# Interleaving the long and the short matmuls of the feature units in a two-block transformer step

## The chip, the core and the metric

The kernel runs on one core of a Trainium2 chip. TensorE (PE) does the matrix products; each product is a weight load (LDWEIGHTS, shown as PEld), which puts the stationary operand into the array, and a MATMUL, which streams the moving operand through it into a bank of PSUM. ScalarE (ACT) and VectorE (DVE) do the elementwise work, SyncE (SP) issues the loads from HBM. The metric is the device time of one execution in microseconds (us). Before the change it was 2745.22 us, the median of three runs between 2745.03 and 2745.55.

## The reference

All arrays are float32, one sequence of 256 tokens, width 2048. The computation is two transformer blocks in a row. Cut to the products:

```python
# first block
h = rms_norm(x);  x = x + sliding_window_attention(h, w_qkv, ...) @ w_o
h = rms_norm(x);  x = x + (silu(h @ w_gate) * (h @ w_up)) @ w_down          # width 5632
# second block
h = rms_norm(x);  proj = h @ w_in                                           # q, k, v, r, gates, pool input
x = x + (g1 * (gated_linear_attention(...) @ wb1) + g2 * (multiscale_pool(...) @ wb2)) @ w_out
h = rms_norm(x);  m = rms_norm(mem)
x = x + cross_attention(h @ w_cq, m @ w_ckv) @ w_co
h = rms_norm(x);  u = conv(h @ w_up_2)                                      # 2 x 5632 columns
x = x + (silu(u_gate) * u_val) @ w_down_2
return rms_norm(x)
```

Nearly all the work is the products of 256 rows of activations with weight matrices, some 480 MB of weights that are each read once.

## The kernel before, in words

**Units.** The weights are cut into 920 units of 256 x 512 (two blocks of 128 rows, `j` = 0 and 1, by 512 columns), in the order in which `weight_units` writes them. SP loads unit `u` into one of five `raw` buffers. ACT makes its high part `whi` in the reduced type fp32r (L861), DVE the low part `wlo` = raw - whi (L1278), both in one of four buffers. The activations stand in SBUF in the same two parts, as `X[..][:, k, 0, :]` (high) and `X[..][:, k, 1, :]` (low), 256 tokens each. A product is then three terms, high by high, low by high and high by low; low by low is dropped.

**Two kinds of units.** A rows unit (`rows_unit`, L427 to L437, 488 of the 920) keeps tokens as rows of the result: the activations are stationary, the weights move, and each of its 12 matmuls has 512 moving columns. Three in a row (L434, L435, L436) go to the same PSUM bank. A feature unit (`feature_unit`, L439 to L451, 432 of the 920: gate and up projections of both feed-forward parts, q and k of the linear attention, and the q and k projections of the cross attention) keeps features as rows: the weights are stationary, in four blocks `f` of 128 columns, and the activations move. It has 16 matmuls, eight long and eight short:

- A long one (L445) has a block of `whi` stationary and the high and the low part of the activations side by side as 512 moving columns, into a whole PSUM bank: columns 0 to 255 collect high by high, columns 256 to 511 collect low by high.
- A short one (L450) has a block of `wlo` stationary and only the high part as 256 moving columns, into columns 0 to 255 of the same bank.

The four blocks `f` have a bank each (`w.banks[f]`). Before the change a unit issues its eight long matmuls (for both `j`) and then its eight short ones.

**What orders the work.** Every engine's program is written out by hand as a loop over the unit number `u`, and engines wait for one another by semaphores. PE waits once per unit for `s.lo`, that is for `wlo` of the unit, ahead of its first matmul (L846), and counts `s.unit` once, at the last matmul of a unit (L451). ACT may write `whi` of unit `u` once PE has finished unit `u - 4`, and runs up to three units ahead of PE (`split_until`, L345). When eight units have been added up in four banks, ACT and DVE evacuate them tile by tile while PE fills four other banks.

**A second place with such a pair.** The gate of the linear attention has a narrow weight of 16 columns. Its products (`gates_narrow` of PE, L544 to L550) run over `k` from 0 to 15 and issue for each `k` a matmul with `wah` and 512 moving columns (L548), and one with `wal` and 256 moving columns (L549), all into one bank (bank 3).

Of the kernel before, what the change touches and what calls it, by code (L numbers as in the profile page):

```python
# [14 lines left out]
P = 128  # L15
# [195 lines left out]
def build(nc, d):  # L211
# [11 lines left out]
    space, X = {}, {}  # L223
# [194 lines left out]
    def tensor():  # L418
# [20 lines left out]
        def feature_unit(u, w):  # L439
            i = u % NSPL  # L440
            for j in range(2):
                both = X[w.x][:, w.xk + j, :, :]
                for f in range(4):
                    b, c = w.banks[f], slice(f * P, (f + 1) * P)
                    pe.matmul(ps[:, b, :], whi[:, i, j, c], both, start=w.begin and j == 0, stop=False)  # L445
            for j in range(2):
                high = X[w.x][:, w.xk + j, 0, :]
                for f in range(4):
                    b, c = w.banks[f], slice(f * P, (f + 1) * P)
                    end = pe.matmul(ps[:, b, 0:256], wlo[:, i, j, c], high, start=False, stop=w.end and j == 1)  # L450
            end.then_inc(s.unit, 1)  # L451

# [351 lines left out]
        for u, w in enumerate(UNITS):  # L804
# [42 lines left out]
            if w.kind == "rows":  # L847
                rows_unit(u, w)
            else:
                feature_unit(u, w)  # L850
# [1045 lines left out]
```

## Time and profile before

| what | value |
|---|---|
| median of three runs | 2745.22 us |
| the profiled execution, its own time | 2745.03 us |
| span of its trace, first to last instruction | 2743.7 us |
| PE busy | 2714.3 us (99%) |
| PE weight loads busy | 2298.2 us (84%) |
| DVE busy | 1685.0 us (61%) |
| ACT busy | 1371.8 us (50%) |
| mean granted TensorE clock | 0.997 |

The span runs from the first to the last instruction; 1.3 us of the execution's time lie around it. PE busy is the share of the span in which at least one matmul is shown as running. Matmuls are pipelined: one is shown for some 390 ns, while the next starts some 230 ns after it. So what a matmul costs is not its own duration but the distance from its start to the start of the next one, which the timeline shows.

### The profile page before, as it was taken

What the parts mean: (1) busy time and instruction counts of PE and PEld (TensorE: products, weight loads), DVE (VectorE), ACT (ScalarE), POOL (GpSimd) and SP (SyncE); (2) the same over time, 40 slices, a digit from 0 to 9 for tenths busy, and PEclk for the clock granted to TensorE, in tenths of its full rate; (3) what the DMA queues carried; (4) which work ended last, traced back from release to release, by engine and by line L of the source; (5) the groups of instructions that cost most, each with busy time, mean ns of one, the idle gap of its engine ahead of it and who ended that gap; (6) DMA issues with size and microseconds to landing.
All of it is one profiled execution on the core that took longest, in us unless ns stands there. A gap on an engine that the chain in (4) does not pass through costs nothing.

```text
span 2743.7 us, 34702 instructions
## 1 busy us (share of the span) xinstructions
PE 2714.3 (99%) x13940; PEld 2298.2 (84%) x13940; DVE 1685.0 (61%) x2438; ACT 1371.8 (50%) x2040; POOL 0.2 (0%) x4
## 2 busy tenths in 40 slices
PE   9999999999999999999999999999999999999998
PEld 7667888888888888888888888888888888888886
DVE  6676566556655664565555655544568756775675
ACT  6665544444434455445444644444455535553554
POOL 0000000000000000000000000000000000000000
PEclk9999999999999999999999999999999999999999
DMA  7334666666666667768696566554566566656654
GB/s 234 112 96 145 185 188 189 193 185 191 187 198 187 182 191 189 170 147 178 188 192 219 172 187 187 190 153 151 183 181 207 184 203 179 199 182 202 187 184 146
DMA packets 256995, 495.54 MB, mean 181 GB/s; under 512 B 17202, under 2 KB 18482, under 8 KB 256323
## 3 DMA queue, kind: packets, MB, share of 16 engines
q1 hardware_dynamic: 256834, 493.33, 61.4%
q8 instruction: 110, 1.80, 0.3%
q14 instruction: 51, 0.41, 0.0%
HBM read 491.17 MB, written 2.10 MB: 180 GB/s over the span
## 4 chain that ended last, share of the span: by engine, by line
PE 97%; ACT 2%; DVE 1%; DMA 0%; issue 0%; SPq 0%; ACTq 0%
PE ps L445 29%; PE ps L434 16%; PE ps L436 16%; PE ps L435 16%; PE ps L450 15%; PE ps L424 1%; PE ps L516 1%; PE ps L619 1%; PE ps L680 1%; PE ps L661 1%; PE ps L536 0%; ACT sS L950 0%; ACT whi L861 0%; DMA raw<-in_attn_w_qkv 0%; PE ps L585 0%; DVE wlo L1278 0%
## 5 line engine op out<-in xcount | busy, mean ns | idle before, releaser
L861 ACT CAST whi<-raw 128x1024 fp32r<-128x1024 f32 x920 | 967.1, 1052 | 1234.0 <-PE ps L436 633.7
L1278 DVE TENSOR_TENSOR wlo<-raw,whi 128x1024 fp32r<-128x1024 f32 x920 | 1121.8, 1222 | 675.8 <-ACT whi L861 674.8
L445 PE MATMUL ps<-XA,whi 128*128 128x512 f32 x1792 | 449.1, 392 | 0.0
L445 PE MATMUL ps<-XC,whi 128*128 128x512 f32 x1664 | 416.9, 392 | 0.0
L434 PE MATMUL ps<-whi,XB 128*128 128x512 f32 x960 | 377.1, 393 | 0.0
L436 PE MATMUL ps<-whi,XB 128*128 128x512 f32 x960 | 374.2, 390 | 0.0
L435 PE MATMUL ps<-wlo,XB 128*128 128x512 f32 x960 | 374.2, 390 | 0.0
L445 PEld LDWEIGHTS ps<-XA,whi 128*128 128x128 f32 x1792 | 322.6, 189 | 57.9
L445 PEld LDWEIGHTS ps<-XC,whi 128*128 128x128 f32 x1664 | 299.5, 189 | 53.7
L434 PE MATMUL ps<-whi,XA 128*128 128x512 f32 x736 | 293.2, 398 | 0.3 <-DVE wlo L1278 0.3
L436 PE MATMUL ps<-whi,XA 128*128 128x512 f32 x736 | 287.9, 391 | 0.0
L435 PE MATMUL ps<-wlo,XA 128*128 128x512 f32 x736 | 287.6, 391 | 0.0
L450 PEld LDWEIGHTS ps<-XA,wlo 128*128 128x128 f32 x1792 | 244.5, 190 | 17.5
L450 PE MATMUL ps<-XA,wlo 128*128 128x256 f32 x1792 | 249.9, 282 | 0.0
L450 PEld LDWEIGHTS ps<-XC,wlo 128*128 128x128 f32 x1664 | 227.0, 190 | 16.2
L450 PE MATMUL ps<-XC,wlo 128*128 128x256 f32 x1664 | 232.0, 282 | 0.0
L434 PEld LDWEIGHTS ps<-whi,XB 128*128 128x128 f32 x960 | 180.6, 188 | 39.1 <-issue 2.5
L436 PEld LDWEIGHTS ps<-whi,XB 128*128 128x128 f32 x960 | 180.5, 188 | 37.8
L435 PEld LDWEIGHTS ps<-wlo,XB 128*128 128x128 f32 x960 | 180.6, 188 | 36.6
L434 PEld LDWEIGHTS ps<-whi,XA 128*128 128x128 f32 x736 | 139.0, 189 | 32.2 <-issue 4.5
L436 PEld LDWEIGHTS ps<-whi,XA 128*128 128x128 f32 x736 | 138.8, 189 | 29.6
L435 PEld LDWEIGHTS ps<-wlo,XA 128*128 128x128 f32 x736 | 139.0, 189 | 27.6
(225 smaller groups left out, 1894.2 us busy)
## 6 DMA issues: line engine op xcount, KB each, us to landing
raw<-in_w_up SPq DMA_DIRECT2D x176, 512.0 KB, 3.8
raw<-in_w_in SPq DMA_DIRECT2D x128, 512.0 KB, 4.9
raw<-in_ffn_w_gate SPq DMA_DIRECT2D x88, 512.0 KB, 3.8
raw<-in_ffn_w_up SPq DMA_DIRECT2D x88, 512.0 KB, 3.8
raw<-in_ffn_w_down SPq DMA_DIRECT2D x88, 512.0 KB, 4.0
raw<-in_w_down SPq DMA_DIRECT2D x88, 512.0 KB, 3.7
raw<-in_w_ckv SPq DMA_DIRECT2D x64, 512.0 KB, 4.0
raw<-in_attn_w_qkv SPq DMA_DIRECT2D x40, 512.0 KB, 4.2
```

Source lines behind the costliest of these rows:

```text
L424: t = pe.transpose(ps[:, bank, c0 + i * P:c0 + (i + 1) * P], src, ident)
L434: pe.matmul(o, xh, whi[:, i, j, :], start=w.begin and j == 0, stop=False)
L435: pe.matmul(o, xh, wlo[:, i, j, :], start=False, stop=False)
L436: end = pe.matmul(o, xl, whi[:, i, j, :], start=False, stop=w.end and j == 1)
L445: pe.matmul(ps[:, b, :], whi[:, i, j, c], both, start=w.begin and j == 0, stop=False)
L450: end = pe.matmul(ps[:, b, 0:256], wlo[:, i, j, c], high, start=False, stop=w.end and j == 1)
L516: e = pe.matmul(ps[:, b, m * nk:(m + 1) * nk], qT[c % 2][:, h, qb * P:(qb + 1) * P], kT[:, c, 0:nk], start=False, stop=m == len(heads) - 1)
L619: e = pe.matmul(o, left[:, h, t * P:(t + 1) * P], r, start=True, stop=True)
L661: e = pe.matmul(ps[:, 2, t * 256:(t + 1) * 256], qcT[:, 4 * h + j, t * P:(t + 1) * P], kmT[:, 4 * h + j, :], start=j == 0, stop=j == 3)
L680: e = pe.matmul(ps[:, j // 2, (j % 2) * 256:(j % 2) * 256 + 256], vm[:, m, h * 512 + j * P:h * 512 + (j + 1) * P], cpT[h % 2][:, m, :], st ...
L861: act.copy(whi[:, u % NSPL, :, :], raw[:, u % NRAW, :, :]).then_inc(s.hi, 1)
L1278: dve.tensor_tensor(wlo[:, u % NSPL, :, :], raw[:, u % NRAW, :, :], whi[:, u % NSPL, :, :].bitcast(F), ALU.subtract).then_inc(s.lo, 1)
```

## The change

`feature_unit` issues the short matmul of a block right behind the long one of the same block, in one loop over `j` and `f`, in place of a second pair of loops behind the first. Count, operands and shapes of the matmuls stay, and so do the semaphores: the one wait at the start of a unit and the one count at its last matmul, which is in both versions the short one of `j` = 1, `f` = 3.

```diff
         def feature_unit(u, w):
             i = u % NSPL
             for j in range(2):
                 both = X[w.x][:, w.xk + j, :, :]
+                high = X[w.x][:, w.xk + j, 0, :]
                 for f in range(4):
                     b, c = w.banks[f], slice(f * P, (f + 1) * P)
                     pe.matmul(ps[:, b, :], whi[:, i, j, c], both, start=w.begin and j == 0, stop=False)
-            for j in range(2):
-                high = X[w.x][:, w.xk + j, 0, :]
-                for f in range(4):
-                    b, c = w.banks[f], slice(f * P, (f + 1) * P)
                     end = pe.matmul(ps[:, b, 0:256], wlo[:, i, j, c], high, start=False, stop=w.end and j == 1)
             end.then_inc(s.unit, 1)
```

With three lines fewer, L445 becomes L446 and L450 becomes L447. The order of PE at the first feature unit (the first unit of the gate projection; `ps` is PSUM, `XB` the operand of the rows unit before it, `XA` that of the feature unit; L424 are transposes that follow). Before:

```order
L434 MATMUL ps<-whi,XB 128x512
L435 MATMUL ps<-wlo,XB 128x512
L436 MATMUL ps<-whi,XB 128x512
L445 MATMUL ps<-XA,whi 128x512 x8
L450 MATMUL ps<-XA,wlo 128x256 x8
L424 MATMUL ps<-spk,x 128x128 x8
L445 MATMUL ps<-XA,whi 128x512 x8
```

And with the change, the same place up to the second pair of the unit:

```order
L435 MATMUL ps<-wlo,XB 128x512
L436 MATMUL ps<-whi,XB 128x512
L446 MATMUL ps<-XA,whi 128x512
L447 MATMUL ps<-XA,wlo 128x256
L446 MATMUL ps<-XA,whi 128x512
L447 MATMUL ps<-XA,wlo 128x256
```

One run of eight long and one run of eight short matmuls have become eight pairs. The other place is the end of the first group of feature units, where the rows units of the down projection begin (`XB` is their operand). Before:

```order
L445 MATMUL ps<-XA,whi 128x512 x8
L450 MATMUL ps<-XA,wlo 128x256 x8
L434 MATMUL ps<-whi,XB 128x512
L435 MATMUL ps<-wlo,XB 128x512
L436 MATMUL ps<-whi,XB 128x512
```

And with the change:

```order
L446 MATMUL ps<-XA,whi 128x512
L447 MATMUL ps<-XA,wlo 128x256
L434 MATMUL ps<-whi,XB 128x512
L435 MATMUL ps<-wlo,XB 128x512
L436 MATMUL ps<-whi,XB 128x512
```

The rows unit now stands behind one short matmul in place of eight; there are eight such places in the program. No instruction moves from one unit to another, and DVE, ACT and SP issue the same instructions in the same order.

## Rows read from the trace of the kernel before

**Rows 1.** Cores: the span and the mean granted TensorE clock.

```profile
core 0: 2743.7 us, clock 0.997
```

**Rows 2.** The page, part 1: busy time, share of the span and instructions of engines.

```profile
PE 2714.3 (99%) x13940; PEld 2298.2 (84%) x13940; DVE 1685.0 (61%) x2438; ACT 1371.8 (50%) x2040; POOL 0.2 (0%) x4
```

**Rows 3.** Groups of instructions: busy us, mean ns of one, idle before them.

```profile
L445 PE MATMUL ps<-XA,whi 128*128 128x512 f32 x1792 | 449.1, 392 | 0.0
L445 PE MATMUL ps<-XC,whi 128*128 128x512 f32 x1664 | 416.9, 392 | 0.0
...
L450 PE MATMUL ps<-XA,wlo 128*128 128x256 f32 x1792 | 249.9, 282 | 0.0
...
L450 PE MATMUL ps<-XC,wlo 128*128 128x256 f32 x1664 | 232.0, 282 | 0.0
```

**Rows 4.** Waits of PE: us in total, times, longest.

```profile
PE ps L536 <- DVE XB L1474: 10.1, 6, 2.5
PE ps L424 <- DMA x<-in_x: 6.4, 2, 5.4
```

**Rows 5.** Timeline of PE, rows unit into feature units: start us, us shown.

```profile
563.33 0.39 PE L436 MATMUL ps<-whi,XB 128*128 128x512 f32 x1
563.56 1.98 PE L445 MATMUL ps<-XA,whi 128*128 128x512 f32 x8
565.37 1.11 PE L450 MATMUL ps<-XA,wlo 128*128 128x256 f32 x8
566.32 2.00 PE L445 MATMUL ps<-XA,whi 128*128 128x512 f32 x8
568.16 1.11 PE L450 MATMUL ps<-XA,wlo 128*128 128x256 f32 x8
569.12 2.00 PE L445 MATMUL ps<-XA,whi 128*128 128x512 f32 x8
...
580.29 2.00 PE L445 MATMUL ps<-XA,whi 128*128 128x512 f32 x8
```

**Rows 6.** Timeline of PE, the narrow gate products, from their second matmul on.

```profile
1043.93 0.28 PE L549 MATMUL ps<-XA,wal 128*16 128x256 f32 x1
1044.04 0.39 PE L548 MATMUL ps<-XA,wah 128*16 128x512 f32 x1
1044.27 0.28 PE L549 MATMUL ps<-XA,wal 128*16 128x256 f32 x1
...
1048.91 0.39 PE L548 MATMUL ps<-XA,wah 128*16 128x512 f32 x1
1049.13 0.27 PE L549 MATMUL ps<-XA,wal 128*16 128x256 f32 x1
1049.25 0.40 PE L434 MATMUL ps<-whi,XA 128*128 128x512 f32 x1
1049.48 0.39 PE L435 MATMUL ps<-wlo,XA 128*128 128x512 f32 x1
```

**Rows 7.** Timeline in windows of 0.02 us: the third and fifth long matmul.

```profile
566.79 0.39 PE L445 MATMUL ps<-XA,whi 128*128 128x512 f32 x1
...
567.25 0.39 PE L445 MATMUL ps<-XA,whi 128*128 128x512 f32 x1
```

**Rows 8.** The same in windows of 0.01 us: third and fifth short matmul first.

```profile
568.39 0.40 PE L450 MATMUL ps<-XA,wlo 128*128 128x256 f32 x2
...
568.63 0.40 PE L450 MATMUL ps<-XA,wlo 128*128 128x256 f32 x2
```

**Rows 9.** Weight loads: of the narrow gate (min/median/max ns), of L445 (busy, mean ns).

```profile
L548 PEld LDWEIGHTS ps<-XA,wah x16: 93/95/98, 1043.6 to 1048.8; 128*16 128x16 f32 x16
...
L445 PEld LDWEIGHTS ps<-XA,whi 128*128 128x128 f32 x1792 | 322.6, 189 | 57.9
```

**Rows 10.** Timeline of ACT and DVE in one feature unit: idle before in brackets.

```profile
404.12 1.05 ACT L861 CAST whi<-raw 128x1024 fp32r<-128x1024 f32 x1 [1.74 <-PE ps L450]
405.20 1.23 DVE L1278 TENSOR_TENSOR wlo<-raw,whi 128x1024 fp32r<-128x1024 f32 x1 [1.57 <-ACT whi L861]
```

## The prediction, made before the changed kernel was run

> **What bounds the kernel now.** I read the clock first: the one core ran at a mean of 0.997 of full speed, so almost all of the span is at the upper of TensorE's two levels, 2.4 GHz, and no clock is left to win [rows 1]. Then the page's busy times: PE is busy for 2714.3 of 2743.7 us, 99% [rows 2]. That alone does not say that PE is the limit, since it might be waiting inside those matmuls. So I read the groups: the long matmuls of the feature units are 1792 + 1664 = 3456, the short ones as many, eight of each in 432 units, and no idle time stands ahead of any of them [rows 3]. What PE waits for at all is elsewhere, 10.1 us in the attention and 6.4 us for the first loads [rows 4]. The producers have room: in a feature unit ACT had stood idle for 1.74 us before its cast and DVE for 1.57 us before its subtraction [rows 10]. So PE's own pace sets the time of a feature unit, and the only question is how that pace depends on the order of long and short matmuls. The last view is therefore the timeline, read by starts. The reader is to see there that five feature units take 580.29 - 566.32 = 13.97 us, 2.794 us each, or 0.3493 us for one long and one short matmul [rows 5]. All 432 units together are 1207 us of the span.
>
> **What the pace is made of.** The first feature unit behind a rows unit takes 565.37 - 563.56 = 1.81 us for its eight long matmuls, 0.226 us each. The next unit, whose long run stands behind a run of short ones, takes 568.16 - 566.32 = 1.84 us [rows 5]. Going from short to long thus costs 0.03 us, once per unit. Where in the run it lies can be seen too: the first two long ones take 566.79 - 566.32 = 0.47 us, 0.235 each, the first four 0.93, and the last four 568.16 - 567.25 = 0.91 us, the pace of the undisturbed run [rows 5, 7]. So the toll sits on the first few long matmuls and then fades. Going from long to short gives a little back: the first two short ones take 568.39 - 568.16 = 0.23 us, the next two 0.24 and the last four 569.12 - 568.63 = 0.49, about 0.12 each [rows 5, 8].
>
> **The change part by part.** It removes and adds no instruction. In each unit it turns one switch of each kind into eight.
>
> - *The switches.* If each switch to a long one cost what it costs now, eight tolls would come. But a toll that follows a run of eight short matmuls need not be that which follows a single short one. The trace has one stretch with exactly the new order: the narrow gate products alternate 512 and 256 moving columns in the same types, into one bank [rows 6]. From the first to the last L549 are 15 pairs in 1049.13 - 1043.93 = 5.20 us, 0.3467 us a pair. That is less than the 0.3493 of a pair in the separated order: the long ones there stand at 0.23, the short ones at 0.11 to 0.12 (1043.93, 1044.04, 1044.27). And the first matmul behind the last short one takes 1049.48 - 1049.25 = 0.23 us, without a run of tolls. With that pace a unit takes 8 x 0.3467 = 2.773 us, and the change gives 3456 x (0.3493 - 0.3467) = 8.9 us. Since the starts are rounded to 0.01 us, 15 pairs leave 0.0007 us a pair open, 2.3 us in all.
>
> - *The weight load.* One thing in the gate stage is smaller: its stationary operand has 16 columns, and its load shows 95 ns against 189 ns for the 128 columns here [rows 9]. In the separated order the load for a long matmul lies beside another long one (0.23 us) in seven cases of eight; in the new order it always lies beside a short one, which covers only 0.12 us. If the cover is too short, the price is that of the short run, where loads of 128 columns lie beside short matmuls all the time: 0.12 us for each short one [rows 8], with the long one still at the 0.23 of the gate stage (0.3467 less a short one of 0.11 to 0.12). Then the pair is 0.350 and the change costs 3456 x 0.0007 = 2 us. From below the bound is that no toll is paid at all, 0.226 + 0.115 (the first two short ones of a run, 0.23) = 0.341, a gain of 28 us. From above it is that every long one pays what the first two of a run pay and the short ones stay at 0.12, 0.355 a pair, a loss of 20 us. I take the gate stage's pace, because it is the nearest row in order and kind, and I take 8 of its 8.9 us, since the wider load can only add. The Trainium skill bears on this doubt (TensorE: Matmul & The Clock Gate, section LDWEIGHTS): the time of a load goes by its columns, columns / 1.2 ns. The trace agrees, 112 columns more are 94 ns more. By that rule a load of 128 columns is an estimated 107 ns, hardly less than a short matmul lasts, so the cover would be just used up and the sum would be the 2 us of loss above in place of the 8 us of gain.
>
> - *The ends of the runs.* At eight places a rows unit follows the last feature unit, and now stands behind one short matmul in place of eight. A toll is 0.03 us, so these are worth at most 8 x 0.03 = 0.2 us, and count for nothing.
>
> - *The same bank twice in a row.* A short matmul now adds to columns that the long one just ahead of it wrote; before, another four to eight matmuls lay between. I cost this at nothing. Rows units send three in a row to one bank and still go on 563.56 - 563.33 = 0.23 us later [rows 5], and all matmuls of the gate stage go to one bank [rows 6].
>
> - *Waits and buffers.* PE still waits for `wlo` once, ahead of the unit, and counts once, behind its last matmul. So no instruction has a new wait, and nothing queues behind one. Evacuations and casts start at the unit's end as before; units shorter by 0.02 us leave them over 1.5 us of slack [rows 10]. Cost: nothing.
>
> The sum, against the profiled execution (2743.7 us of span, 1.3 around it, 2745.0 in all; the median of the runs is 0.2 above): 2745 - 8 = 2737 us.
>
> **The rivals.**
>
> - *The load takes the cover's place (no change).* The pair goes at 0.350, and 2 us are lost: 2747 us. For it speaks the load's width [rows 9]; against it, that the first two short ones of a run already take 0.115 each with loads of 128 columns [rows 8]. [...]
> - *Every long matmul starts late (slower).* Behind each short matmul the long one pays the 0.235 us of the first two of a run, and with one long matmul between two short ones it never recovers; the short ones stay at 0.12. The pair is 0.355, and 20 us are lost: 2765 us. This decides as soon as a pair takes more than 0.3493 + 5.5/3456 = 0.351 us. For it speaks that today's toll does need about four long ones to fade [rows 7]; against it, that in the gate stage it is not seen.
> - *The toll vanishes (much faster).* If it takes a run of several short ones to build the toll up, single ones pay none: 0.341 a pair and 2717 us. Against it: the gate stage, which alternates and does not go that fast.
>
> **How the numbers follow.** A measurement of this kernel can tell about 0.2%, 5.5 us, from no change. I give the forecast 0.54, and about a fifth of that (0.10) to gains under 5.5 us; the vanishing toll 0.08; the load rival and the skill's rule together 0.23; the late starts 0.15. So faster is 0.44 + 0.08 = 0.52, no change 0.10 + 0.23 = 0.33, slower 0.15. The forecast's own range is 2733 to 2741 us. The range for 8 in 10 goes from 2727, which leaves out the larger half of the vanishing toll, to 2750, which takes in the load rival and leaves out most of the late starts.
>
> **What would show it.** In the timeline of the changed kernel the starts of two neighbouring long matmuls tell the pair: 0.347 us for the forecast, 0.350 for the load, 0.355 and more for late starts, 0.341 without toll. A feature unit would take 2.77 us from start to start in place of 2.79, and rows units would stay at 0.226 us a matmul. The waits of PE should be those of before; a wait of feature units for `wlo`, or idle time ahead of them, would show that the producers mattered after all. The prediction is wrong if the pair with 128 stationary columns differs from that with 16, or if adding to one bank twice in a row shows as longer starts of the long ones.

## The result, and the profile after

The changed kernel is slower by 0.5%: 2759.51 us median (2757.53 to 2760.39, six runs) against 2745.34 us (2745.03 to 2745.55, six runs), a ratio of 1.0051 with a 95% interval of 1.0041 to 1.0060. That is 14 us the other way from the forecast of 2737 us, and outside its range.

First the views that answer to those of before: the cores (span and granted clock), the page's busy times, and the groups of long (L446) and short (L447) matmuls.

```profile
core 0: 2757.5 us, clock 0.998
...
PE 2728.0 (99%) x13940; PEld 2295.1 (83%) x13940; DVE 1686.0 (61%) x2438; ACT 1374.0 (50%) x2040; POOL 0.2 (0%) x4
...
L446 PE MATMUL ps<-XA,whi 128*128 128x512 f32 x1792 | 633.4, 399 | 0.0
L446 PE MATMUL ps<-XC,whi 128*128 128x512 f32 x1664 | 588.4, 399 | 0.0
L447 PE MATMUL ps<-XA,wlo 128*128 128x256 f32 x1792 | 502.9, 281 | 0.0
L447 PE MATMUL ps<-XC,wlo 128*128 128x256 f32 x1664 | 467.3, 281 | 0.0
...
PE ps L533 <- DVE XB L1471: 10.1, 6, 2.6
PE ps L424 <- DMA x<-in_x: 6.6, 2, 5.5
```

Nothing that usually explains a loss has changed. The mean clock is 0.998 against 0.997 [rows 1], the count of matmuls is the same [rows 2], there is still no idle time ahead of a feature unit's matmul [rows 3], and the waits are those of before [rows 4]. The producers have no less room, as these two rows of the timeline (from another unit; idle before in brackets) show beside [rows 10]:

```profile
577.42 1.05 ACT L858 CAST whi<-raw 128x1024 fp32r<-128x1024 f32 x1 [1.77 <-PE ps L447]
578.51 1.23 DVE L1275 TENSOR_TENSOR wlo<-raw,whi 128x1024 fp32r<-128x1024 f32 x1 [1.59 <-ACT whi L858]
```

The busy time of a group misleads here: L446 and L447 show more of it than L445 and L450 in [rows 3], 1221.8 against 866.0 us for the long ones, only because neighbours of different lines now overlap and are counted in both. The starts tell. This is the timeline of PE (start us, us shown) where a rows unit is followed by the second group of feature units:

```profile
565.65 0.39 PE L436 MATMUL ps<-whi,XB 128*128 128x512 f32 x1
565.88 0.39 PE L446 MATMUL ps<-XA,whi 128*128 128x512 f32 x1
566.11 0.28 PE L447 MATMUL ps<-XA,wlo 128*128 128x256 f32 x1
566.22 0.40 PE L446 MATMUL ps<-XA,whi 128*128 128x512 f32 x1
566.45 0.28 PE L447 MATMUL ps<-XA,wlo 128*128 128x256 f32 x1
566.57 0.40 PE L446 MATMUL ps<-XA,whi 128*128 128x512 f32 x1
566.81 0.28 PE L447 MATMUL ps<-XA,wlo 128*128 128x256 f32 x1
566.93 0.40 PE L446 MATMUL ps<-XA,whi 128*128 128x512 f32 x1
567.16 0.28 PE L447 MATMUL ps<-XA,wlo 128*128 128x256 f32 x1
567.28 0.40 PE L446 MATMUL ps<-XA,whi 128*128 128x512 f32 x1
...
571.52 0.40 PE L446 MATMUL ps<-XA,whi 128*128 128x512 f32 x1
```

The first pair takes 566.22 - 565.88 = 0.34 us, the next three together 567.28 - 566.22 = 1.06, and so it goes on: from 566.22 to 571.52 are 15 pairs in 5.30 us, 0.3533 us a pair. In the separated order a pair took 0.3493 [rows 5]. If all 3456 pairs took 0.0040 us more, that would be 13.8 us, and the spans differ by 2757.5 - 2743.7 = 13.8 us.

But one stretch of the same trace goes at another pace. These are the same two instructions, same tiles and shapes, in the feature units of the linear attention's q and k, behind a stretch of plain float32 matmuls:

```profile
1127.35 0.40 PE L446 MATMUL ps<-XA,whi 128*128 128x512 f32 x1
1127.59 0.28 PE L447 MATMUL ps<-XA,wlo 128*128 128x256 f32 x1
1127.70 0.39 PE L446 MATMUL ps<-XA,whi 128*128 128x512 f32 x1
1127.93 0.27 PE L447 MATMUL ps<-XA,wlo 128*128 128x256 f32 x1
1128.05 0.40 PE L446 MATMUL ps<-XA,whi 128*128 128x512 f32 x1
...
1136.37 0.40 PE L446 MATMUL ps<-XA,whi 128*128 128x512 f32 x1
```

From 1127.35 to 1136.37 are 26 pairs in 9.02 us, 0.3469 us a pair: the forecast's pace. So one order of instructions has two lasting paces in one execution. By their starts, some 400 of the 432 units take 2.82 to 2.83 us, 0.3533 a pair on average, and some ten take 2.77, 0.347 a pair.

Nor is it simply the instructions directly ahead that differ. In this trace the second unit of the cross attention's k projection and the second unit of the last feed-forward part both stand behind alternating pairs and eight equal transposes (L424). From the third pair of these units on:

```profile
1623.39 0.40 PE L446 MATMUL ps<-XC,whi 128*128 128x512 f32 x1
...
1630.46 0.40 PE L446 MATMUL ps<-XC,whi 128*128 128x512 f32 x1
...
2012.13 0.39 PE L446 MATMUL ps<-XC,whi 128*128 128x512 f32 x1
...
2019.07 0.39 PE L446 MATMUL ps<-XC,whi 128*128 128x512 f32 x1
```

The first has 20 pairs in 1630.46 - 1623.39 = 7.07 us, 0.3535 a pair, the other 20 in 2019.07 - 2012.13 = 6.94 us, 0.347. That is what the experiments had to explain.

### The profile page after: what moved, and what is told of

The parts are those of the page before. It is cut to its first block, busy times and chain, and to the rows that moved or that the text cites. A ratio compares the mean times of both kernels' runs of the same rounds, so it can differ in the third digit from the quotient of the medians.

```text
span 2757.5 us, 34702 instructions
## 1 busy us (share of the span) xinstructions
PE 2728.0 (99%) x13940; PEld 2295.1 (83%) x13940; DVE 1686.0 (61%) x2438; ACT 1374.0 (50%) x2040; POOL 0.2 (0%) x4
## 4 chain that ended last, share of the span: by engine, by line
PE 97%; ACT 1%; DVE 1%; DMA 0%; issue 0%; SPq 0%; ACTq 0%
PE ps L446 29%; PE ps L434 16%; PE ps L436 16%; PE ps L435 16%; PE ps L447 15%; PE ps L424 1%; PE ps L513 1%; PE ps L616 1%; PE ps L677 1%; PE ps L658 1%; PE ps L533 0%; ACT sS L947 0%; ACT whi L858 0%; PE ps L582 0%; DMA x<-in_x 0%; DVE wlo L1275 0%
## 5 line engine op out<-in xcount | busy, mean ns | idle before, releaser
L446 PE MATMUL ps<-XA,whi 128*128 128x512 f32 x1792 | 633.4, 399 | 0.0
L446 PE MATMUL ps<-XC,whi 128*128 128x512 f32 x1664 | 588.4, 399 | 0.0
L447 PE MATMUL ps<-XA,wlo 128*128 128x256 f32 x1792 | 502.9, 281 | 0.0
L447 PE MATMUL ps<-XC,wlo 128*128 128x256 f32 x1664 | 467.3, 281 | 0.0
L446 PEld LDWEIGHTS ps<-XA,whi 128*128 128x128 f32 x1792 | 336.7, 188 | 83.4
L446 PEld LDWEIGHTS ps<-XC,whi 128*128 128x128 f32 x1664 | 312.7, 188 | 77.7
L447 PEld LDWEIGHTS ps<-XA,wlo 128*128 128x128 f32 x1792 | 338.4, 189 | 0.2
L447 PEld LDWEIGHTS ps<-XC,wlo 128*128 128x128 f32 x1664 | 314.3, 189 | 0.2
```

## The experiments

The theories, as they stood in the expectations:

- **A, rhythm.** Strict alternation can settle into either of two rhythms, 0.3467 or 0.3533 us a pair. What stands ahead of a run (its entry) picks one, and the run keeps it.
- **B, same bank.** A short matmul that adds to the bank just written by the long one delays the next start.
- **C, cover.** The load of 128 columns for a long matmul lies beside a short one and is late each time; every switch from short to long has its price.

For each experiment only `feature_unit` was rewritten, with `long(j, f)` and `short(j, f)` for the two matmuls; the edits are shown in short form. `U_F1` and `U_F2` are the first units of the two feed-forward parts, `U_CK` and `U_CQ` those of the cross attention's k and q projections. A group is a stretch of feature units that follow one another. The medians of before, taken on the same chip, are 2745.2 to 2745.4 us.

**The short matmul goes to another bank.**

```diff
-                    end = short(j, f)
+                    end = short(j, (f + 2) % 4)   # but j = 0 of units that open their banks: f
```

> Strict alternation as in the change, but each short matmul goes to the bank two blocks away from the long one just ahead of it (in the first half of a unit that opens its banks it stays with its own). Theory A (rhythm): alternation has two lasting rhythms, 0.3467 us a pair as in the narrow gate products and 0.353 us as in most units of the changed kernel, and the bank has no part in it; most units at 0.353 again, 2755 to 2762 us. Theory B (same bank): the long starts come late because the short one adds to columns just written; then pairs at 0.347 and 2735 to 2739 us. Theory C (cover): the load of 128 columns under the short matmul is late; 2757 to 2761 us with every pair at 0.353.

Measured: 2760.33 us, ratio 1.0052 (1.0037 to 1.0067). No gain: in the second group of its trace 12 pairs take 604.53 - 600.29 = 4.24 us, 0.3533 a pair as in the change. So B falls.

**Runs of two, and runs of four.**

```diff
-  for j: for f in 0..3: long(j, f); short(j, f)
+  for j: for f in (0, 2): long(j, f); long(j, f + 1); short(j, f); short(j, f + 1)     # twos
+  for j: long(j, 0..3); short(j, 0..3)                                               # fours
```

> Two long matmuls, then their two short ones, four times a unit. Theory A (rhythm): another order has its own rhythm, not a sum of switches; 2736 (two pairs at 0.3467 each) to 2760, not on the line between before and after. Theory C (each switch from short to long costs the same): the change bought 7 more switches a unit for 14.2 us, so 3 more cost 6 us, 2751 us. Theory B (same bank): a bank is written again after one matmul in between, so the cost is gone and the time is that of before, 2745 us, or less.

> Four long matmuls and their four short ones, for each of the two blocks of rows. Theory A (rhythm): the first four long ones of a run take 0.93 us (rows of before), the toll is paid twice a unit and the second switch back gives 0.007 us, so about 11 ns a unit more, 2750 us. Theory C (each switch costs the same 4.7 ns): 2747 us. Theory B (same bank): as before, 2745 us.

Measured: twos 2742.48 us, ratio 0.9990 (0.9981 to 0.9999); fours 2751.05 us, ratio 1.0021 (1.0012 to 1.0031). With 1, 3, 7 switches more a unit than before, the time moves by +6, -3 and +14 us. A price for each switch, as C has it, would make these lie on a line, and they don't. (A's range for the twos was so wide that a hit says little, and the twos alone would fit B as well.) The timeline of the twos:

```profile
599.61 0.63 PE L444 MATMUL ps<-XA,whi 128*128 128x512 f32 x2
600.07 0.40 PE L449 MATMUL ps<-XA,wlo 128*128 128x256 f32 x2
600.30 0.63 PE L444 MATMUL ps<-XA,whi 128*128 128x512 f32 x2
...
605.88 0.40 PE L444 MATMUL ps<-XA,whi 128*128 128x512 f32 x1
```

and of the fours:

```profile
599.72 1.09 PE L444 MATMUL ps<-XA,whi 128*128 128x512 f32 x4
600.65 0.63 PE L449 MATMUL ps<-XA,wlo 128*128 128x256 f32 x4
601.12 1.09 PE L444 MATMUL ps<-XA,whi 128*128 128x512 f32 x4
...
608.14 1.09 PE L444 MATMUL ps<-XA,whi 128*128 128x512 f32 x4
```

The twos have 18 pairs in 605.88 - 599.61 = 6.27 us, 0.3483 a pair, less than the separated order; the fours 24 in 8.42 us, 0.3508. For the fours the first four long ones take 600.65 - 599.72 = 0.93 us, just what the first four of a run of eight took [rows 5, 7], and now they take it twice a unit. Adding up these tolls gave the expected 2750 us.

**The old order in one unit of eight.**

```diff
+            if w.begin:    # units that open their banks
+                order = all eight long, then all eight short
```

> As the change, but each unit that opens its banks (one in eight, 56 of 432) keeps the separated order; so alternation starts anew behind a run of eight short matmuls every eight units. Theory A (rhythm): what stands ahead picks the rhythm, so all groups start alike and either nearly all units run at 0.3467 (2738 us) or nearly all at 0.353 (2757 us); none in between for long. Theory B and C: seven eighths of the loss, 2757 to 2758 us.

Measured: 2756.75 us, ratio 1.0041 (1.0026 to 1.0056). Behind a run of eight short ones alternation takes the slow rhythm in all the long groups. By itself this did not part A from C.

**One extra plain matmul ahead of a run, and four.** The only addition is work that computes nothing, at 8 of the 432 units.

```diff
+            if u in (U_F1 + 8, U_F1 + 96, U_F1 + 192, U_CK + 8, U_CQ, U_F2 + 8, U_F2 + 96, U_F2 + 192):
+                pe.matmul(ps[:, w.banks[0], 0:224], ones[:, :], spk[:, 0:224], start=True, stop=True)   # or four of them
```

> As the change, with one extra plain float32 matmul (224 columns, its result is overwritten) ahead of the first long one at eight places where a long run of feature units begins. Theory A (rhythm, set by what stands ahead): behind plain matmuls the changed kernel ran at 0.3467 us a pair, so the runs that follow take that rhythm and keep it; all runs would give 2736 us plus 8 x 0.25 for the extra work, 2738 to 2742 us; if only some runs change, each unit that does gives 0.053 us. Theory C (the load under the short matmul is late each time): the loss stays, 2759 to 2762 us.

> The same with four extra plain matmuls at each of the eight places. Theory A: the rhythm is chosen by the phase at the end of the drain, so the runs may fall out otherwise than with one, each wholly at 0.3467 or wholly at 0.353; 2743 us if all are quick, up to 2766 if none. Theory C: 2764 to 2766 us.

Measured: one, 2741.67 us, ratio 0.9986 (0.9976 to 0.9995); four, 2764.53 us, ratio 1.0069 (1.0052 to 1.0086). With one, a kernel that does more work than the changed one is 18 us faster than it. The timeline with one, at the place shown above (the plain matmul is run as two):

```profile
562.91 0.39 PE L436 MATMUL ps<-whi,XB 128*128 128x512 f32 x1
563.14 0.54 PE L452 MATMUL ps<-spk,ones 128*128 128x224 f32 x2
563.35 0.55 PE L444 MATMUL ps<-XA,whi 128*128 128x512 f32 x1
563.74 0.28 PE L449 MATMUL ps<-XA,wlo 128*128 128x256 f32 x1
563.86 0.40 PE L444 MATMUL ps<-XA,whi 128*128 128x512 f32 x1
...
569.06 0.39 PE L444 MATMUL ps<-XA,whi 128*128 128x512 f32 x1
...
740.66 0.40 PE L444 MATMUL ps<-XA,whi 128*128 128x512 f32 x1
```

and with four, at the same place:

```profile
564.69 1.68 PE L453 MATMUL ps<-spk,ones 128*128 128x224 f32 x8
566.04 0.56 PE L444 MATMUL ps<-XA,whi 128*128 128x512 f32 x1
566.43 0.28 PE L449 MATMUL ps<-XA,wlo 128*128 128x256 f32 x1
566.55 0.39 PE L444 MATMUL ps<-XA,whi 128*128 128x512 f32 x1
...
571.85 0.40 PE L444 MATMUL ps<-XA,whi 128*128 128x512 f32 x1
...
746.75 0.40 PE L444 MATMUL ps<-XA,whi 128*128 128x512 f32 x1
```

Fifteen pairs behind one take 569.06 - 563.86 = 5.20 us, 0.3467 a pair; behind four 571.85 - 566.55 = 5.30 us, 0.3533. The group keeps the pace with which it begins: the last rows are its last long matmuls, 510 pairs on, 740.66 - 563.86 = 176.80 us (0.3467 a pair) behind one and 746.75 - 566.55 = 180.20 us (0.3533) behind four. C, a fixed price for each switch, falls, since the loads and their cover are the same in both.

But the number of plain matmuls is not what picks the rhythm. One led to the quick rhythm at all eight places; four led to the slow one at the four groups that follow a rows unit and at `U_CQ`, and to the quick one at the three others, `U_F1 + 8`, `U_CK + 8` and `U_F2 + 8` (136 units). These are long matmuls behind the four at `U_F1 + 8`:

```profile
322.66 0.40 PE L444 MATMUL ps<-XA,whi 128*128 128x512 f32 x1
...
327.86 0.39 PE L444 MATMUL ps<-XA,whi 128*128 128x512 f32 x1
```

Here 15 pairs take 327.86 - 322.66 = 5.20 us, 0.3467 a pair. Theory A had left this open, as the phase at the end of the plain matmuls: each run went wholly one way or wholly the other.

**The entry in twos, without extra work.** One unit at each of the same eight places is ordered in twos, all others alternate.

> As the change, but the one unit at each of those eight places goes in twos (two long, two short), without extra work. Theory A: if the entry picks the rhythm, whole runs change to 0.3467 (2737 to 2745 us) or none does (2758 to 2760); the eight units themselves are worth under 0.4 us. Theory C: 2758 us.

Measured: 2746.74 us, ratio 1.0005 (0.9995 to 1.0014), 13 us less than the change for a new order in 8 units. The expectation's either-or for the total missed: the four groups that follow a rows unit became quick, and the other places stayed slow. The timeline at the second group:

```profile
565.92 0.62 PE L444 MATMUL ps<-XA,whi 128*128 128x512 f32 x2
566.38 0.40 PE L449 MATMUL ps<-XA,wlo 128*128 128x256 f32 x2
...
568.70 0.40 PE L444 MATMUL ps<-XA,whi 128*128 128x512 f32 x1
...
573.90 0.39 PE L444 MATMUL ps<-XA,whi 128*128 128x512 f32 x1
```

Behind the unit in twos, 15 pairs take 573.90 - 568.70 = 5.20 us, the quick rhythm.

**A double at the start of every unit.** Every unit begins with two long and two short ones and then alternates.

> Every unit begins with two long and two short matmuls and alternates from there on (six pairs). Theory A: the one double at the start of every unit throws the phase anew each time, so all units go alike, between 2.773 and 2.83 us, and where is not foretold; 2737 to 2760 us. Theory C (each short to long switch costs the same): six of seven extra switches, 2757 us.

Measured: 2746.93 us, ratio 1.0006 (0.9996 to 1.0015), 10 us below what C had foretold. A's total held, but its "all units go alike" missed: in most of the trace units of 2.82 and of 2.77 us take turns (starts 580.92, 583.74, 586.51 and 589.33 us), though the order in them is the same.

**Two attempts at the best version.** One with units in twos at all entries, one with twos at the four groups behind rows units and a single plain matmul at the three other places.

```diff
+            twos = [U_F1 + 96, U_F1 + 192, U_F2 + 96, U_F2 + 192]
+            twos += [g + n for g in (U_F1, U_CK, U_F2) for n in range(5)]         # first attempt
+            if u in (U_F1 + 8, U_CK + 8, U_F2 + 8): the plain matmul              # second attempt
```

> As the change, but 19 units in twos and no extra work: the first unit of the second and third group of both feed-forward parts, and the first five units of the first groups and of the cross attention's projections, which reach to behind their last interruption. Theory A: the four groups that follow a rows unit go at 0.3467 us a pair, as with the entry in twos before; whether the other three runs do is not foretold, since they are entered from another stretch of plain matmuls. All quick: 2737 to 2739 us; the three slow: 2746 us, each run of some 55 units 3 us.

> As the change, with the entry in twos at the four groups that follow a rows unit, and one extra plain matmul (224 columns) at the ninth unit of the three other runs. Theory A: both have shown that they lead to 0.3467, so all long runs are quick: 2736.5 and 3 x 0.2 for the plain matmuls and some 24 slow units at their heads (1.3 us), 2738 to 2741 us. Theory C: 2758 us.

Measured: 2746.55 us, ratio 1.0004 (0.9995 to 1.0013), and 2739.08 us, ratio 0.9977 (0.9968 to 0.9986). The first falls out as its slow case had it: the three runs behind an interruption stay slow, at 0.353 us a pair. The second is faster than both kernels, by 6 us than before and by 20 than the change, and within the expected 2738 to 2741; in its trace all seven long runs go at 0.3467 behind their new entries.

**Narrow loads.** Only 16 of the 128 stationary columns are loaded and multiplied in most half units (a half unit is one `j`), so the kernel leaves out most of the product.

```diff
+                m = P if (w.begin and j == 0) or (w.end and j == 1) else 16
-                    b, c = w.banks[f], slice(f * P, (f + 1) * P)
+                    b, c = w.banks[f], slice(f * P, f * P + m)      # and ps[0:m, ...]
```

> The changed kernel's order with only 16 of the 128 stationary columns of long and short matmuls (so 112 of 128 features of the product are left out), but for the half units that open and close the banks. Theory A: the width of the load has no part, the runs stay at 0.353 us a pair as they are entered in the same way, 2755 to 2762 us; a change of phase at each half unit of full width may move some. Theory C (the load of 128 columns under the short matmul is late): seven eighths of the units at 0.3467, 2738 us.

Measured: 2748.16 us, ratio 1.0009 (0.9999 to 1.0019). Neither expectation holds. The timeline in the second group:

```profile
599.62 0.40 PE L447 MATMUL ps<-XA,whi 128*16 128x512 f32 x1
...
605.92 0.39 PE L447 MATMUL ps<-XA,whi 128*16 128x512 f32 x1
```

Here 18 pairs take 6.30 us, 0.3500 a pair. So narrow loads do not free alternation from a slow rhythm, but the slow rhythm is about half as slow (0.0033 above 0.3467 in place of 0.0066). The width thus has a part in how slow it is. The edit narrows the load and the written result together, so which of the two does it is not shown.

## Why the prediction was wrong, by its own steps

- *What bounds the kernel: right.* PE's pace alone moved, with the clock, the waits and the slack of ACT and DVE as before.
- *The switches: this step failed.* Its term, 8.9 us of gain of which 8 were kept, came out as 14 us of loss. It took the pace of an order from one stretch that has this order, the gate products, 0.3467 us a pair [rows 6], and multiplied it by 3456. The pace exists, and in these very units: 26 pairs at 0.3469, and behind one extra plain matmul whole groups at 0.3467. But it is one of two rhythms, and most groups are entered in a way that leads to the other, 0.3533. The step left out that the pace may depend on what PE did before the stretch. That the neighbours ahead matter could be seen before, where a long run took 1.81 us behind a rows unit and 1.84 behind short ones [rows 5]; the prediction took it for a toll that fades, as it does in that order, and not for a state that a run may keep.
- *The weight load: no price of its own, but a part in the slow rhythm.* The prediction took 0.9 us off the gain for it, and named 0.350 a pair, 2 us of loss, as what it might cost. The quick rhythm is reached with full loads, at the 0.3467 of the gate products with 16 columns, so a load of 128 columns beside a short matmul shows no price by itself. But the slow rhythm is 0.3533 with full loads and 0.3500 with narrow loads and results. The sign that the prediction named, a pair with 128 stationary columns that differs from one with 16, thus shows in the slow rhythm and not in the quick one. By the columns rule of the Trainium skill (TensorE: Matmul & The Clock Gate, section LDWEIGHTS) a load of 128 columns is an estimated 107 ns. The groups at 0.3467 show no loss from it; that a cover so nearly used up must cost 2 us was the prediction's own inference, and it is not borne out.
- *The rivals.* The slower one, late starts that never recover, comes nearest: it gave 0.355 a pair and 20 us with a chance of 0.15, and 0.3533 and 14 us were measured, above its own point of decision of 0.351. Its pattern was right for the slow rhythm (late starts that do not recover for a whole run), but it had no place for a quick one in the same units. Its reason against, that the gate stage does not show it, was the same mistake as in the forecast. The range ended at 2750 because of that chance.
- *Same bank: right at nothing.* With the bank changed the time was 2760.33 us, against 2759.51.
- *Ends of runs, waits and buffers: right at nothing.* The waits of PE are those of before, and at each of the eight places the first eight matmuls of the rows units take within 0.03 us of what they took.

What stays open: why the two rhythms hold themselves, and which phase of PE at the entry leads to which. The runs show that the entry decides, and that it is not only the kind and number of the instructions directly ahead (eight transposes, and four plain matmuls, led to either rhythm); that a mechanism of loads and streams locked in step lies behind it was not shown.

## What to carry to other kernels

Where TensorE is never idle, read the distance from start to start, in several stretches with the same order and with different neighbours ahead; a pace taken from one stretch may hold only with its entry. Before an order of matmuls is dropped as slow, try it with another entry: here one small matmul, or one unit in another order, at each of eight places moved 13 to 18 us. An order that does not depend on its entry (runs of two, 0.348 us a pair in every long group of its trace) may be worth more than one that is quicker only when it falls into step.

## What the runs showed of the hardware that was not expected

Alternating matmuls of 512 and 256 moving columns settle into one of two lasting rhythms, 0.3467 or 0.3533 us a pair, 1.9% apart, with the granted clock, the operands and the loads the same; a group of 64 units kept its rhythm over 510 pairs to its end. One plain matmul at its head led to the quick one and four of them to the slow one there, but to the quick one at three other places. The two differ in their period too: read to the nanosecond, the starts of the slow rhythm repeat every three pairs (1060 ns in the changed kernel) and those of the quick one every two (693 ns in the run with one plain matmul). And the time is not monotone in the length of the runs: eight 0.3493, four 0.3508, two 0.3483, one 0.3533 or 0.3467 us a pair.
